# VectorE's copy of the causal mask, placed in the program of VectorE in a two-layer trunk on eight cores

### What does this kernel compute?

```python
z = jnp.einsum('bhqd,bhkd->bhqk', q_blk, k).astype(jnp.float32) * scale
mask = key_pos[None, :] < q_pos[:, None]
log_1m = jnp.where(mask, jax.nn.log_sigmoid(-z), 0.0)
tail = lax.cumsum(log_1m, axis=3, reverse=True) - log_1m
a = jnp.where(mask, jnp.exp(jax.nn.log_sigmoid(z) + tail), 0.0)
return jnp.einsum('bhqk,bhkd->bhqd', a.astype(v.dtype), v)
```

### Which lines change?

The wait for the mask's DMA and the copy to bf16 leave the place ahead of the list and stand at the head of `queries_lo`, VectorE's part of the stage `turn_q`. The DMA itself stays where it is in SyncE's program.

```diff
             dve.wait_ge(const_ready, 6)
             nc.vector.tensor_scalar(NEGBELOW[:], TRIF[:], -1.0, -1.0, ALU.mult, ALU.add).then_inc(rounded, 1)
-            dve.wait_ge(mask_loaded, 16)
-            nc.vector.tensor_copy(MASKB[:], MASKF[:].unsqueeze(2).broadcast_to([P, QB, 2])).then_inc(mask_ready, 1)
-
             def sum_halves(norm, rows=OWN):
...
             def queries_lo():
+                dve.wait_ge(mask_loaded, 16)
+                nc.vector.tensor_copy(MASKB[:], MASKF[:].unsqueeze(2).broadcast_to([P, QB, 2])).then_inc(mask_ready, 1)
                 for h in range(2):
                     rows = slice(h * HD, (h + 1) * HD)
```

### Where does the old version spend its time?

One profiled execution on the slowest core, in us unless ns is written; L12 is line 12 of the kernel. 1 busy time (PEld: TensorE's weight loads), 2 busy tenths in 40 slices (PEclk: granted clock), 3 DMA queues, 4 the chain that ended last, 5 costly groups with the idle time before them and its releaser, 6 DMA issues.

```text
span 377.1 us, 5004 instructions; the slowest of 8 cores (374.0 to 377.1 us)
## 1 busy us (share of the span) xinstructions
PE 338.1 (90%) x1761; PEld 257.7 (68%) x1761; DVE 294.5 (78%) x396; ACT 272.0 (72%) x408; POOL 5.8 (2%) x19
## 2 busy tenths in 40 slices
PE   1849999999999999997999999999466798888995
PEld 1539887988899898974666666666355575656753
DVE  2618778575876766887999999989488699999994
ACT  4664847665775668468987877859265999999990
POOL 4000000000000000100000000000000000000000
PEclk9988999989999999999999999999866989999999
DMA  7995997523111111499999999999999999999950
GB/s 164 314 318 209 287 312 253 157 58 110 56 53 60 58 56 58 122 274 332 344 332 286 354 334 348 345 320 314 349 341 344 311 327 335 342 347 306 325 203 14
DMA packets 26632, 92.11 MB, mean 244 GB/s; under 512 B 3264, under 2 KB 3344, under 8 KB 26608
## 3 DMA queue, kind: packets, MB, share of 16 engines
q1 hardware_dynamic: 26608, 91.79, 75.3%
HBM read 91.52 MB, written 0.26 MB: 243 GB/s over the span
## 4 chain that ended last, share of the span: by engine, by line
PE 68%; DVE 17%; issue 4%; DMA 4%; ACT 3%; SPq 3%; ACTq 0%; DVEq 0%
PE PS L1052 19%; PE PS L1053 19%; PE PS L1054 19%; DVE WL L747 12%; DMA MASKF<-in_mask 4%; PE PS L1252 3%; PE PS L1253 2%; ACT WH L465 2%; SPq L388 1%; DVE F L957 1%; PE PS L1166 1%; PE PS L1164 1%; SPq L385 1%; DVE XG L944 1%; SPq L381 1%
## 5 line engine op out<-in xcount | busy, mean ns | idle before, releaser
L747 DVE TENSOR_TENSOR WL<-RAW,WH 128x1024 fp32r<-128x1024 f32 x164 | 191.9, 1217 | 14.6 <-ACT WH L465 14.3
L465 ACT ACTIVATE WH<-RAW 128x1024 fp32r<-128x1024 f32 x164 | 162.7, 1050 | 1.4 <-DMA RAW<-in_weights 0.4
L1052 PE MATMUL PS<-WH,HH 128*128 128x256 f32 x128 | 37.7, 294 | 5.4 <-DVE WL L747 5.4
L1052 PE MATMUL PS<-WH,HT 128*80 128x512 f32 x104 | 41.4, 398 | 1.1 <-DVE WL L747 1.1
L1054 PE MATMUL PS<-WH,HT 128*80 128x512 f32 x104 | 40.9, 394 | 0.0
L1053 PE MATMUL PS<-WL,HT 128*80 128x512 f32 x104 | 40.9, 393 | 0.0
L1252 PE MATMUL PS<-WH,HT 128*128 128x512 f32 x88 | 37.9, 431 | 0.0
L1053 PE MATMUL PS<-WL,HH 128*128 128x256 f32 x128 | 36.6, 286 | 0.0
L1253 PE MATMUL PS<-WL,HT 128*128 128x512 f32 x88 | 36.6, 416 | 0.0
L1054 PE MATMUL PS<-WH,HL 128*128 128x256 f32 x128 | 36.6, 286 | 0.0
L1052 PE MATMUL PS<-HH,WH 128*128 128x512 f32 x64 | 27.4, 428 | 8.9 <-DVE WL L765 7.6
(11 more groups left out here) (168 smaller groups left out, 597.6 us busy)
## 6 DMA issues: line engine op xcount, KB each, us to landing
RAW<-in_weights SPq DMA_DIRECT2D x164, 512.0 KB, 18.4
XT<-in_x_t SPq DMA_DIRECT2D x8, 256.0 KB, 7.9
RAW<-in_weights SPq DMA_DIRECT2D x4, 256.0 KB, 7.8
XOT<-in_x_q_t SPq DMA_DIRECT2D x1, 320.0 KB, 10.3
XQ<-in_x_q SPq DMA_DIRECT2D x1, 320.0 KB, 13.7
X<-in_x_own SPq DMA_DIRECT2D x1, 320.0 KB, 10.2
GAIN<-in_rows SPq DMA_DIRECT2D x1, 320.0 KB, 7.6
GAIN_MIX<-in_rows SPq DMA_DIRECT2D x1, 320.0 KB, 18.4
```

The source lines that it names most:

```text
L465: nc.scalar.activation(WH[W_SLOT[i]][:], RAW[RAW_SLOT[i]][:], ACT.Copy).then_inc(w_hi, 1)
L747: nc.vector.tensor_tensor(WL[RAW_SLOT[i]][:], RAW[RAW_SLOT[i]][:], WH[W_SLOT[i]][:].bitcast(F32), ALU.subtract).then_inc(w_lo, 1)
L1052: nc.tensor.matmul(out_, lh, rh, start=start, stop=False, skip_group_check=check)
```

### How long did it take before?

| what | value |
|---|---|
| times of two runs | 379.57 and 406.89 us, median 393.23 |
| profiled execution, its own time | 378.81 us |
| its span, slowest core (core 4) | 377.1 us; the eight cores 374.0 to 377.1 |
| TensorE busy | 338.1 us (90%) |
| VectorE busy | 294.5 us (78%) |
| ScalarE busy | 272.0 us (72%) |
| chain of waits, shares of the span | TensorE 68%, VectorE 17%, DMA 4%, of which the mask's DMA is the whole |
| mask's DMA, issue to landing | 13.5 us, issued at 13.4 us |
| VectorE's wait for it, cores 0, 1, 3, 4, 7 | 7.5, 9.0, 8.7, 8.5, 9.2 us |
| SyncE's wait for the tokens' statistics | 16.1 us, once |

### What was predicted before the run?

The prediction took the kernel, where the change acts, to be bound by the mask's DMA, which nothing needs yet. Of a 5.2 us shift at the statistics, 5.1 us reach the end: 379.3 - 5.1 = 374.2 us, range 371.3 to 377.8.

### What happened to the run time?

Run time went down by 1.1%.

The kernel after the change takes 375.19 us (median), the kernel before beside it on the same chip 379.24 us. The ratio is 0.9887, with a 95% interval of 0.987 to 0.9905, that is 4.3 us less. It is faster beyond its interval and within 2%. Each kernel had one execution in the chip's slower state (406.89 and 393.74 us), which is in the medians and not in the ratio, so the medians lie 4.05 us apart. The profiled execution took 374.73 us, with a span of 373.0 us on its slowest core, core 2; before it was 377.1 us.

A forecast was written before the change was run, and what follows sets the result against it.

The forecast's parts named there:

- the DMA of the mask bound the start: At the third item, VectorE stands 8.49 us for the mask's DMA and TensorE idles from 22.8 to 28.2 us.
- the moved copy cost nothing: The 0.18 us mask copy, moved some 50 us later where VectorE still waits for ScalarE's high halves, costs nothing.
- the gain cut off by the squares: At the statistics, squares ending at 23.14 us plus 4.27 us of additions limit the shift to 5.2 us; TensorE waits 1.8.
- the granted clock at nothing beyond this: At the first value products, regaining full clock adds nothing to the 5.2 us, since its loss falls into time now spent waiting.
- nearly all of the shift reach the end: Behind the statistics TensorE is busy without a gap and weight loads move along, so 5.1 us remain at the end.
- A loss of some 14 us in the two networks: Contrary case: new low clock or weight contention in the two networks, ending at 388 us; slower by over 2% had chance 0.04.
- The sum: Whole kernel: 379.3 us before, less the 5.1 us shift at the end, gives 374.2 us, 1.3% less.

### Why was the prediction right, and where one step missed?

The main cause of the measured outcome is one wait. VectorE stood 7.5 to 9.2 us at the head of its list for the DMA of a 10 KB mask that is first read at 77.8 us, some 50 us after it has landed, and behind that wait lay the low half of the third weight item, for which TensorE idled 4.0 to 6.3 us. The change takes this off the path: 379.24 to 375.19 us, ratio 0.9887. With the wait kept and the copy alone moved, the kernel took 380.04 us beside 380.5 for the kernel before; with the copy kept and the DMA issued early enough, 376.27 us.

- The forecast had the DMA of the mask bound the start, and the moved copy cost nothing: right. The copy, 0.17 us, runs at 70.85 us, right behind a wait of VectorE for ScalarE, and TensorE waits for nothing there. Before the change the wait stopped everything behind it, also what needs no mask: the third item's low half began at 26.98 us, 0.1 us after the copy had, on an item that ScalarE had finished 7.4 us earlier:

```profile
18.48 1.06 ACT L465 ACTIVATE WH<-RAW 128x1024 fp32r<-128x1024 f32 x1 [0.41 <-DMA RAW<-in_weights]
```

The Trainium skill says in "PSUM — Partial Sum Buffer", section "Engine vs sequencer instructions", that VectorE's queue is strictly first in, first out. The trace agrees.
- The forecast had the gain cut off by the squares: right. The additions follow ScalarE's squares at once, at 23.39 us, and TensorE waits 1.2 to 2.2 us for them on seven cores and 0.5 us on the eighth, where 1.8 us was forecast. The shift at the statistics was 5.7 us in the mean of the cores, where 5.2 us was forecast from one core. The sums themselves were ready 5.1 us earlier; the rest is that before the change the value products, at half the clock, ended behind the sums, so that the statistics began 0.8 us after them, for 0.15 us after the change.
- The forecast put the granted clock at nothing beyond this: the step that missed. The low clock, which before the change had come in the long idle time and fallen on the value products, where the sums hid most of it, was taken to be gone. It came back: on seven of eight cores TensorE ran at about half its clock, the 1.2 GHz level, from about 28 to 32 us, now behind the wait for the squares, on the statistics and the products after them. Of the 5.7 us only 3.9 were left at the scores; the one core that kept its clock went from the statistics to the scores in 45.1 us, the others in 46.6 to 48.2. With the wait filled by eight products that nothing reads, seven cores kept the full clock and the kernel took 374.26 us, ratio 0.9842 for 0.9887.
- The forecast had nearly all of the shift reach the end: right for what was left at the scores, 3.9 us there and 4.2 us at VectorE's last addition. TensorE is busy without a gap in the attention behind the scores, and the loads have slack: held back to 34.0 us, nearly as late as before the change (34.8), they left the time at 375.89 us. A loss of some 14 us in the two networks, which would have ended at 388 us, did not come.
- The sum, 379.3 - 5.1 = 374.2 us: the term that was too large is the shift at the end, 5.1 us forecast and 4.3 us measured (0.0113 of 379.24 us). The time was forecast at 374.2 us and is 375.19. That it is so close is partly luck: a shift at the statistics 0.5 us larger than forecast and a loss of 1.8 us by the clock partly cancel.

Of the clock, "TensorE: Matmul & The Clock Gate", section "What's actually happening", in the Trainium skill says that 1.2 GHz is the state of an idle array and that sustained work brings 2.4 GHz. The trace agrees on both levels: the granted clock is 0.50 or 1.00 on either side of each change, and the values between are means over a stretch.

### What carries over to other kernels?

An engine's program is a queue: a wait for something that is needed late, put early in it, holds up everything behind it. Look in the chain of waits for a DMA whose data no one reads soon, and put the wait beside the first use, or issue the DMA ahead of the bulk loads; here both are worth about 1% (ratios 0.9887 and 0.9907). The gain is not the wait's length but what the next limit leaves of it, and where a short new gap is left on TensorE, its clock can take another part of the gain.

### What did the runs show of the hardware?

- A small DMA was as late as the large ones around it. The 5 KB of the vectors, issued first, landed after 1.6 us; the 10 KB of the mask, issued at 13.4 us behind the inputs and six items, after 13.5 us (13.2 to 14.6 on the eight cores), and issued at 6.7 us, after 8.5 us (6.6 to 8.8). The 320 KB that were issued 0.5 us ahead of the mask took 13.7 us, so the two landed within 0.3 us. The Trainium skill, "SBUF — State Buffer", section "The DMA setup-cost knee (why "@ 1 MiB" ≠ asymptote)", puts the fixed part of a DMA at roughly 2 us. The 1.6 us lie near it. That the rest of the mask's time is the loads ahead of it fits the two places of its issue, but no run here separates it.
